# Index queries formed for tokens 128 to 519 only, in one matmul of 392 columns per k-tile and pass

**Profile.** One profiled execution on the slowest core, in us unless ns is written; L12 is line 12 of the kernel. 1 busy time (PEld: TensorE's weight loads), 2 busy tenths in 40 slices (PEclk: granted clock), 3 DMA queues, 4 the chain that ended last, 5 costly groups with the idle time before them and its releaser, 6 DMA issues.

```text
span 2330.9 us, 46328 instructions
## 1 busy us (share of the span) xinstructions
PE 2285.7 (98%) x18418; PEld 2227.7 (96%) x18418; DVE 1508.3 (65%) x2080; ACT 1016.2 (44%) x1280; POOL 1035.4 (44%) x791
## 2 busy tenths in 40 slices
PE   8999999999999999989999999999999999999997
PEld 8978999999999999989999999999999999999996
DVE  5258825555555654587777777777766667666686
ACT  5141222222232423456666666666533343443354
POOL 3423323333333444545544555544555555445553
PEclk9999999999999999999999999999999999999998
DMA  7422313333333444447677777666876666655632
GB/s 232 128 82 82 108 53 91 88 93 93 84 83 87 137 140 126 125 123 204 195 192 199 198 204 204 193 195 197 288 241 224 215 209 211 215 186 188 210 108 83
DMA packets 470754, 367.88 MB, mean 158 GB/s; under 512 B 18162, under 2 KB 436146, under 8 KB 470066
## 3 DMA queue, kind: packets, MB, share of 16 engines
q1 hardware_dynamic: 456082, 346.85, 50.6%
q10 hardware_dynamic: 14512, 18.79, 2.5%
HBM read 287.80 MB, written 77.80 MB: 157 GB/s over the span
## 4 chain that ended last, share of the span: by engine, by line
PE 65%; issue 16%; POOL 13%; DVE 4%; DMA 1%; ACT 1%; SPq 0%; POOLq 0%; ACTq 0%; DVEq 0%
PE psum L698 33%; PE psum L662 31%; POOL w_lo L627 13%; PE psum L695 1%; DMA x_in<-in_x_prompt_dram 0%; DMA raw<-in_w_down_dram 0%; DMA xr<-x_transposed 0%; DVE a_lo L1809 0%; DVE xr L1586 0%; DVE ndiag L2192 0%; DVE w_lo L1947 0%; DVE x_lo L2011 0%; DVE a_lo L1596 0%; DVE t_sum L2004 0%; DVE rk L1564 0%
## 5 line engine op out<-in xcount | busy, mean ns | idle before, releaser
L627 POOL TENSOR_TENSOR w_lo<-raw,w_hi 128x512 fp32r<-128x512 f32 x512 | 668.9, 1333 | 651.2 <-ACT w_hi L1342 645.3
L698 PE MATMUL psum<-bs,w_hi 128*128 128x260 f32 x3584 | 646.3, 283 | 2.6 <-DVE xr L2064 1.4
L598 POOL TENSOR_TENSOR w_lo<-w_raw,w_hi 128x512 fp32r<-128x512 f32 (+1 forms) x268 | 354.5, 1345 | 613.0 <-ACT w_hi L1145 612.9
L662 PE MATMUL psum<-a_hi,w_hi 128*128 128x260 f32 (+1 forms) x2144 | 614.6, 287 | 6.5 <-DVE a_lo L1596 3.0
L662 PE MATMUL psum<-a_hi,w_lo 128*128 128x260 f32 (+1 forms) x2144 | 607.7, 283 | 0.0
L662 PE MATMUL psum<-a_lo,w_hi 128*128 128x260 f32 (+1 forms) x2144 | 605.9, 283 | 0.0
L698 PEld LDWEIGHTS psum<-bs,w_hi 128*128 128x128 f32 x3584 | 552.2, 188 | 4.0 <-issue 3.6
L698 PE MATMUL psum<-bs,w_lo 128*128 128x260 f32 x1792 | 506.1, 282 | 0.0
L662 PEld LDWEIGHTS psum<-a_hi,w_hi 128*128 128x128 f32 (+1 forms) x2144 | 404.4, 189 | 11.3 <-DVE a_lo L1596 3.7
L662 PEld LDWEIGHTS psum<-a_lo,w_hi 128*128 128x128 f32 (+1 forms) x2144 | 404.2, 189 | 1.9 <-issue 1.9
L662 PEld LDWEIGHTS psum<-a_hi,w_lo 128*128 128x128 f32 (+1 forms) x2144 | 404.3, 189 | 0.0
(11 more groups left out here) (328 smaller groups left out, 3569.5 us busy)
## 6 DMA issues: line engine op xcount, KB each, us to landing
raw<-in_w_up_dram SPq DMA_DIRECT2D x128, 512.0 KB, 6.2
raw<-in_w_down_dram SPq DMA_DIRECT2D x128, 512.0 KB, 4.9
bs<-hidden_blocks SPq DMA_DIRECT2D x56, 1040.0 KB, 8.9
w_raw<-in_w_in_dram SPq DMA_DIRECT2D x100, 512.0 KB, 3.8
hidden_blocks<-hc_hi SPq DMA_DIRECT2D x32, 910.0 KB, 4.6
hidden_blocks<-hc_lo SPq DMA_DIRECT2D x32, 910.0 KB, 8.7
w_raw<-in_w_out_dram SPq DMA_DIRECT2D x32, 512.0 KB, 3.9
x_transposed<-xr ACTq DMA_DIRECT2D x2, 2080.0 KB, 7.1
```

Source lines behind the costliest of these rows:

```text
L598: last = nc.gpsimd.tensor_tensor(w_lo[:, slot, part, 0:cols], w_raw[:, raw, part, 0:cols], w_hi[:, slot, part, 0:cols].bitcast(F32), ALU.s ...
L627: last = nc.gpsimd.tensor_tensor(w_lo[:, ring(n), part, :], raw[:, b, part, :], w_hi[:, ring(n), part, :].bitcast(F32), ALU.subtract)
L662: last_mm = nc.tensor.matmul(out[:, half, :], w[:, slot, k, 0:cols], a[:, k0 + k, half * HT:(half + 1) * HT], start=(first and k == 0 and ...
L698: return nc.tensor.matmul(out, lhsT, rhs, start=start, stop=stop, skip_group_check=True)
```

**Starting point.**

| what | before |
|---|---|
| median of 3 runs | 2333.1 us (2331.62 to 2333.18) |
| span of the profiled execution | 2330.9 us |
| TensorE busy, share of the span | 2285.7 us, 98% |
| TensorE weight loads busy | 2227.7 us, 96% |
| VectorE busy | 1508.3 us, 65% |
| ScalarE busy | 1016.2 us, 44% |
| GpSimd busy | 1035.4 us, 44% |
| chain that ended last | PE 65%, issue 16%, POOL 13%, DVE 4% |

**Reference program.**

```python
h = rmsnorm(x, norm1_g)
proj = h @ w_in                                   # 2048 -> 6480 columns
qa, ka, va, qi, ki, wi, qr, kr, vr, gr = jnp.split(proj, cuts, axis=-1)
...
k_sel = min(TOPK_MAX, L // 4)                     # 128
s = jnp.einsum('bqhd,bkd->bqhk', qqi, kif)        # 16 index heads of 64
score = jnp.einsum('bqhk,bqh->bqk', relu(s), ww) * (IDX_HEAD_DIM ** -0.5)
score = jnp.where(kpos <= pp, score, -jnp.inf)    # causal
_, idx = lax.top_k(score, k_sel)
... # softmax attention over the chosen keys
```

**Change tried.** The index queries of tokens 0 to 127 are no longer formed. For tiles 2 to 9 the two matmuls of 260 columns become one of 392 (tokens 128 to 519), in one PSUM bank, and VectorE scales 392 columns out of it. Weights, their loads, casts and subtractions, and all other tiles are as they were.

```diff
+TOKEN_HALVES = (slice(0, HT), slice(HT, T))
+LATER_TOKENS = (slice(P, T),)
...
+        def late(p):
+            return G[:, 2 * p, 0:T - P]
...
-            def unit(n, slot, hi, lo, out, first, last, k0=0, cols=P, ready=None):
+            def unit(n, slot, hi, lo, out, first, last, k0=0, cols=P, ready=None, parts=TOKEN_HALVES):
...
-                    for half in range(2):
+                    for half, tokens in enumerate(parts):
                         for part, (w, a) in enumerate(((w_hi, hi), (w_hi, lo), (w_lo, hi))):
                             last_mm = nc.tensor.matmul(
-                                out[:, half, :], w[:, slot, k, 0:cols], a[:, k0 + k, half * HT:(half + 1) * HT],
+                                out[:, half, :], w[:, slot, k, 0:cols], a[:, k0 + k, tokens],
...
-                out = pair(m_static % 2)[0:cols]
+                out = (pair(m_static % 2) if parts is TOKEN_HALVES else late(m_static % 2).unsqueeze(1))[0:cols]
...
             def qi_tile(t, **kw):
-                tile(TILE_QI + t, TILE_QI + t, unit_of(TILE_QI + t), unit_of(TILE_QI + t), **kw)
+                tile(TILE_QI + t, TILE_QI + t, unit_of(TILE_QI + t), unit_of(TILE_QI + t), parts=LATER_TOKENS, **kw)
...
+            def scaled_later(out, m, p):
+                dve.wait_ge(s_used, 2 * m + 2)
+                v.tensor_tensor(out, late(p), rb[:, P:T], ALU.mult).then_inc(s_evac, 1)
...
             def qi_taken(t):
-                scaled(halves(qi[:, t, :]), TILE_QI + t, (TILE_QI + t) % 2)
+                scaled_later(qi[:, t, P:T], TILE_QI + t, (TILE_QI + t) % 2)
```

More of the change, by code:

```diff
@@ L659, in unit, with tile @@
                         ready(k0 + k)
-                    for half in range(2):
+                    for half, tokens in enumerate(parts):
                         for part, (w, a) in enumerate(((w_hi, hi), (w_hi, lo), (w_lo, hi))):
                             last_mm = nc.tensor.matmul(
-                                out[:, half, :], w[:, slot, k, 0:cols], a[:, k0 + k, half * HT:(half + 1) * HT],
+                                out[:, half, :], w[:, slot, k, 0:cols], a[:, k0 + k, tokens],
                                 start=(first and k == 0 and part == 0), stop=(last and k == 7 and part == 2))
                 return last_mm
-            def tile(m, m_static, n, base_unit, cols=P, ready=None, between=None):
-                out = pair(m_static % 2)[0:cols]
+            def tile(m, m_static, n, base_unit, cols=P, ready=None, between=None, parts=TOKEN_HALVES):
+                out = (pair(m_static % 2) if parts is TOKEN_HALVES else late(m_static % 2).unsqueeze(1))[0:cols]
                 if m_static >= 2:
                     pe.wait_ge(s_evac, m - 1)
-                a = unit(n, base_unit % RING, a_hi, a_lo, out, True, False, 0, cols, ready)
+                a = unit(n, base_unit % RING, a_hi, a_lo, out, True, False, 0, cols, ready, parts)
                 a.then_inc(s_used, 1)
@@ L675, in tile @@
                     between()
-                b = unit(n + 1, (base_unit + 1) % RING, a_hi, a_lo, out, False, True, 8, cols, ready)
+                b = unit(n + 1, (base_unit + 1) % RING, a_hi, a_lo, out, False, True, 8, cols, ready, parts)
                 b.then_inc(s_used, 1)
@@ L769, in _ @@
                     tile(TILE_QI + 2 + 2 * i + u, TILE_QI + 2 + u, unit_of(TILE_QI + 2) + 4 * i + 2 * u,
-                         unit_of(TILE_QI + 2 + u))
+                         unit_of(TILE_QI + 2 + u), parts=LATER_TOKENS)
             qi_tile(6)
@@ L1677, in _ @@
                     t = 2 + 2 * i + u
-                    scaled(halves(row(qi, t)), TILE_QI + t, (TILE_QI + u) % 2)
+                    scaled_later(row(qi, t)[:, P:T], TILE_QI + t, (TILE_QI + u) % 2)
             qi_taken(6)
```

**Predicted.** The prediction took TensorE's matmuls to bound the changed stretch, up to the last index-query tile. From 2333.1 us it took 23.5 for narrower matmuls, added 1 for a wait and took 0.1 for VectorE's scaling: 2310.5 us, range 2307 to 2316.

**Effect.** Run time went down by 0.85%.

The kernel takes 2312.75 us (median of 4 runs, 2311.09 to 2312.89) against 2332.36 us before, a ratio of 0.9915 with a 95% interval of 0.9903 to 0.9926: 19.6 us faster.

The account below looks back on a forecast made before the run.

Parts of the forecast that it names:

- main term: Index queries on TensorE: 48 matmuls of 392 columns a tile replace 96 of 260; eight tiles save 23.5 us.
- The wait at unit 10: TensorE in the index queries: unit 10 is cast only after the index keys' norm, costing about 1 us.
- Behind the stage everything follows TensorE and moves forward as a whole: Work after the index queries: all of it comes earlier along with TensorE; no term of its own in the sum.
- The supply: Weights for the index queries: needed every 4.2 to 4.3 us, cast 3.9 us apart, staying ahead after unit 10.
- The sum: Whole kernel: 2333.1 - 23.5 (matmuls) + 1 (wait at unit 10) - 0.1 (VectorE's last scaling) = 2310.5 us.
- The way to no gain: Index-query weights: norm and page loads hold them at 5.74 us a unit, about 2333 us; 0.04 for within 0.2%.

**Why the prediction was right.**

**The main cause.** The kernel is faster because TensorE streams 392 columns in one matmul in 178.5 ns where it streamed two times 260 in 2 x 119.5 ns. A tile of the index queries takes 8.57 instead of 11.47 us, and eight save 23.2 us. Leaving out columns does not do it alone: with the same 392 columns in two matmuls of 196, each took 111.6 ns, a tile 10.71 us, and the kernel 2324.2 us. Taken in this order, 6.1 of the 23.2 us come from the columns left out, and 17 from streaming the others in one go; fewer matmuls with all 520 columns were not tried.

**The size of the main term.** The prediction said 180 ns a matmul and 22.6 us if the time goes with the columns, 174 ns and 25 us with a fixed part, and took 23.5. It was 178.5 ns and 23.2 us. The scaling by columns held from 260 to 392; it would have failed downwards, as the two matmuls of 196 show (90 ns by columns, 111.6 measured).

**The wait at unit 10.** The prediction expected TensorE to wait about 1 us for unit 10 (half a weight tile), which is cast behind the norm of the index keys; it was 2.27 us. It took the norm to come forward with TensorE unchanged. But it came forward into GpSimd's subtractions: beside them three of VectorE's operations took 1.07, 0.94 and 1.53 us, where the kernel before had 0.28, 0.17 and 0.49. With the subtraction of unit 9 held back until after the norm, the latter two went back to 0.17 and 0.49 us.

**"Behind the stage everything follows TensorE and moves forward as a whole": the step that failed.** From the last index-query tile to the end of the index scores the kernel before took 34.1 us, the changed one 37.5. The supply did stay ahead of the index queries, as forecast (4.0 against 4.3 us a unit), but no longer ahead enough for ScalarE's program, which casts unit 23, half a weight tile of the next stage, before the first relu of the scores. Before, this cast waited for TensorE to free the ring and began as the tile was done; now it waited for its load until 3.7 us after. Why the load was that late is open: norm, loads and page loads stand on the chain together, and the one run that moved unit 10 and the second tile ahead (2312.5 us) did not part them. With that one cast moved behind the relus, and all else as changed, the stretch took 32.6 us and the kernel 2307.8 us. So late weights of the next stage took 3.4 us of the gain; by the same run 4.95 us were there to be had.

**The sum.** 23.2 us less 2.3 and 3.4 leave 17.5 us that the profiles show as the change's own (20.7 - 3.4 = 17.3 by the stretches); the medians differ by 19.6 us, and by 19.0 from the 2331.7 us of ten later runs of the kernel before. The remaining 1.5 to 2 us are not settled. The spans of the two profiles differ by 21.8 us; in them the kernel before is 1.0 us behind at the start, ahead of the change, and 3.5 us slower after the scores, of which 1.5 stand beside a granted clock of 0.97 in the output projection, and 1.3 are a reload. After the scores, the five profiles of kernels with 392 columns have 2150.6 to 2152.2 us and the one of the kernel before 2154.5; one profile can't tell whether that repeats. The profiled execution of the changed kernel, 2311.09 us, is also the fastest of its four. The time lay inside the range, 2.25 us above the forecast. With 17.5 us alone it would have been 2314.9 us, 4.4 above and still inside: the sum had no term for the other 2 us, and that part of its nearness is luck.

**The way to no gain.** The prediction's rival was that norm and page loads hold the weights at 5.74 us a unit, so that nothing is gained. That did not come about: from unit 12 on the loads came every 4.0 us. But norm and page loads do stand on the chain that made unit 23 late.

**What to carry to other kernels.**

When a product loses part of its columns, look first at whether the rest can be streamed in fewer and longer matmuls; here, in the order tried, that was worth nearly three times as much as the columns. Then look behind the stage: an engine whose program prepares the next stage's operands ahead of this stage's last work was timed by the old, slower pace, and its order has to be set anew. Work that comes earlier can also fall beside another engine's work that it didn't meet before.

**What the runs showed of the hardware.**

**A matmul's distance to the next, by its width.** With one weight load to each matmul, at a granted clock of 1.00 (2.4 GHz): 111.6 ns at 196 columns, 119.5 at 260, 178.5 at 392. From 260 to 392 this is 0.45 to 0.46 ns a column; at 196 the time has hardly fallen. At the lower level (1.2 GHz), in which one profile had a few matmuls, 392 columns took 326 ns. TensorE's timeline of the changed kernel shows that at 260 columns the number of weight columns doesn't set the pace: in the tile of the index keys (kiwi), with 80 weight columns instead of 128, 14 matmuls take 1.68 us, 120 ns each.

```profile
44.77 0.28 PE L670 MATMUL psum<-a_hi,w_lo 128*80 128x260 f32 x1
...
46.45 0.28 PE L670 MATMUL psum<-a_lo,w_hi 128*80 128x260 f32 x1
```

What holds 196 columns at 111.6 ns was not tried. The Trainium skill, page "TensorE: Matmul & The Clock Gate", section "LDWEIGHTS (loading the stationary operand)", gives a weight load as its columns over 1.2, in ns; by that an estimate for 128 columns is 107 ns. The measured 111.6 ns lies close to it, which agrees with a limit by weight loads but doesn't show it. The same page of the Trainium skill, section "Back-to-back issue gap", gives columns over 2.4 plus 2.5 ns for the gap of an isolated matmul at the higher clock; by that an estimate is 111 and 166 ns for 260 and 392 columns. The Trainium skill adds there that in a stream with weight loads this is too much at large widths. Here the trace's 119.5 and 178.5 ns are 8% longer than the estimate, not shorter, and they decide.

**VectorE beside GpSimd.** Operations of VectorE of 0.17 to 0.49 us took up to 1.53 us while GpSimd ran its subtractions of 1.27 us, and a reduction beside them kept its 0.49 us. The Trainium skill, page "SBUF — State Buffer", section "SBUF: two separate sides", says that the two engines share a port pair which one of them holds for a whole instruction, against VectorE's operations with two SBUF inputs or in a two-port mode. The run with the subtraction held back agrees: the tensor-tensor operation fell by 1.04 us and the small one by 0.77, neither by more than one subtraction.
